# Ten homes in place of four for the half pieces of the weights, as other buffers die

## The edit

Six more homes for a half piece join the four of the ring, each when the buffer that held its memory is no longer read: `kmt` (keys of the memory; from piece `k2`), two homes `w_late` over the cache, values and state of the sampled token (from `gb1`), three homes `w_last` over keys and values of the prompt (`wo1` and the first half of `gu0`). `ff` moves to the place of the prompt's keys and values. Once joined, a home goes round in the same queue, so that the distance between a half and the one that frees its home grows from 4 to 5, 7 and 10. A load into a new home waits for the last reader of the old buffer. The store of C_sample gets a semaphore of its own, on which the loads into `w_late` wait.

```diff
-                     [("kt", [P, KT_TILES, 4, P]), ("v", [P, KT_TILES, 512])])
+                     [("kt", [P, KT_TILES, 4, P]), ("v", [P, KT_TILES, 512])],
+                     [("ff", [P, FT, N]), ("w_last", [P, 3, HW])])
...
                      [("kct", [P, G, 4, P]), ("vc", [P, G, 512]), ("cs", [P, 4, DV]), ("vsel", [P, H, DH])],
-                     [("ff", [P, FT, N])])
+                     [("w_late", [P, 2, HW])])
...
-        self.w_in = [sem(f"w_in{i}") for i in range(RING)]
+        self.homes = [self.w[:, i, :] for i in range(RING)]
+        self.homes += [self.kmt[:].rearrange("p m j t -> p (m j t)")]
+        self.homes += [b["w_late"][:, i, :] for i in range(2)] + [b["w_last"][:, i, :] for i in range(3)]
+        self.w_in = [sem(f"w_in{i}") for i in range(len(self.homes))]
+        self.plan_homes()
...
+    def plan_homes(self):
+
+        joins = {2 * PIECE["k2"]: 4, 2 * PIECE["gb1"]: 5, 2 * PIECE["gb1"] + 1: 6, 2 * PIECE["wo1"]: 7,
+                 2 * PIECE["wo1"] + 1: 8, 2 * PIECE["gu0"]: 9}
+        queue, times, held = [(i, None) for i in range(RING)], {}, []
+        for n in range(2 * len(NAMES)):
+            home, last = (joins[n], None) if n in joins else queue.pop(0)
+            times[home] = times.get(home, 0) + 1
+            held.append((home, times[home], last))
+            queue.append((home, n))
+        self.held = held
+
     def slot(self, p, half):
-        return self.w[:, (2 * p + half) % RING, :]
+        return self.homes[self.held[2 * p + half][0]]
+
+    def wait_slot(self, eng, n):
+
+        home, times, _ = self.held[n]
+        eng.wait_ge(self.w_in[home], 16 * times)
...
+        self.at_joined = step("smp", 5), step("value", 3) + 1
...
     def load_slot(self, s):
 
         sp, p, half = self.nc.sync, s // 2, s % 2
-        if s >= RING:
-            sp.wait_ge(self.s["w_used"], s - RING + 1)
-            if (s - RING) // 2 in self.sampled:
-                sp.wait_ge(self.s["acc_set"], self.sampled.index((s - RING) // 2) + 1)
+        home, times, last = self.held[s]
+        if last is not None:
+            sp.wait_ge(self.s["w_used"], last + 1)
+            if last // 2 in self.sampled:
+                sp.wait_ge(self.s["acc_set"], self.sampled.index(last // 2) + 1)
+        elif home == 4:
+            sp.wait_ge(self.s["s_kq"], 4)
+        elif home in (5, 6):
+            sp.wait_ge(self.s["p_pv"], 2)
+            sp.wait_ge(self.s["cs_out"], 16)
+            sp.wait_ge(self.s["p_o"], 1)
+        elif home > 6:
+            sp.wait_ge(self.s["a_pv"], 4)
...
-            self.out(sp, o["C_sample"], self.cs[:])
+            sp.dma_start(o["C_sample"], self.cs[:]).then_inc(s["cs_out"], 16)
```

More of the change, by code:

```diff
@@ L201, in __init__ @@
         self.plan_steps()
-        names = ("g_ea kq_sq mean_in c_in wif_in xown_in mask_in kc_in cs_in x_sq x_red x_sum x_rs x_gained rs_set rs_rows rs_rowd x_normed mm "
+        names = ("cs_out g_ea kq_sq mean_in c_in wif_in xown_in mask_in kc_in cs_in x_sq x_red x_sum x_rs x_gained rs_set rs_rows rs_rowd x_normed mm "
                  "w_used ev ev_d ones_set acc_set g_mm g_ab g_ln g_rows g_exp g_tr g_trd g_bc g_bcd nrm kq_tr "
@@ L301, in wait @@
         eng.wait_ge(self.s[pair[0]], pair[1])
+    def plan_homes(self):
[8 more added lines that the diff above has]
+        self.held = held
     def slot(self, p, half):
-        return self.w[:, (2 * p + half) % RING, :]
+        return self.homes[self.held[2 * p + half][0]]
+    def wait_slot(self, eng, n):
+        home, times, _ = self.held[n]
+        eng.wait_ge(self.w_in[home], 16 * times)
     def pe_weights(self, p, half):
-        s = 2 * p + half
-        self.nc.tensor.wait_ge(self.w_in[s % RING], 16 * (s // RING + 1))
+        self.wait_slot(self.nc.tensor, 2 * p + half)
     def operand(self, unit, k):
@@ L387, in w_part @@
     def w_part(self, w, p, k):
-        return w[:, (2 * p + k // 4) % RING, (k % 4) * CW:(k % 4 + 1) * CW]
+        if w is self.w:
+            return self.slot(p, k // 4)[:, (k % 4) * CW:(k % 4 + 1) * CW]
+        return w[:, self.held[2 * p + k // 4][0], (k % 4) * CW:(k % 4 + 1) * CW]
     def x_part(self, v, half):
@@ L404, in split_w_act @@
         slot = 2 * p + half
-        act.wait_ge(self.w_in[slot % RING], 16 * (slot // RING + 1))
+        self.wait_slot(act, slot)
         if q == 3:
@@ L610, in plan_steps @@
         self.at = at
+        step = lambda name, i: next(u for u in at if (name, i) in at[u])
+        self.at_joined = step("smp", 5), step("value", 3) + 1
     def up(self, f):
@@ L1377, in sample_product @@
             elif k % 4 == 0:
-                slot = 2 * p + k // 4
-                dve.wait_ge(self.w_in[slot % RING], 16 * (slot // RING + 1))
+                self.wait_slot(dve, 2 * p + k // 4)
             x = self.xr[:, k, 2 * P:2 * P + 1]
@@ L1442, in load_slot @@
         sp, p, half = self.nc.sync, s // 2, s % 2
-        if s >= RING:
-            sp.wait_ge(self.s["w_used"], s - RING + 1)
-            if (s - RING) // 2 in self.sampled:
-                sp.wait_ge(self.s["acc_set"], self.sampled.index((s - RING) // 2) + 1)
+        home, times, last = self.held[s]
[11 more added lines that the diff above has]
+            sp.wait_ge(self.s["a_pv"], 4)
+        to = self.homes[home]
         if p < DOWN:
-            sp.dma_start(self.w[:, s % RING, :], self.t["w_pieces"][p, half]).then_inc(self.w_in[s % RING], 16)
+            sp.dma_start(to, self.t["w_pieces"][p, half]).then_inc(self.w_in[home], 16)
         else:
             n = FT // 2 * P
-            sp.dma_start(self.w[:, s % RING, 0:n], self.t["w_down"][p - DOWN, half]).then_inc(self.w_in[s % RING], 16)
+            sp.dma_start(to[:, 0:n], self.t["w_down"][p - DOWN, half]).then_inc(self.w_in[home], 16)
     def out(self, eng, dst, src):
@@ L1477, in released @@
     def released(self, s):
-        p, half = s // 2, s % 2
+        home, _, before = self.held[s]
+        if before is None:
+            joined = {4: self.first["k0"] + 5, 5: self.at_joined[0], 6: self.at_joined[0]}
+            return joined.get(home, self.at_joined[1])
+        p, half = before // 2, before % 2
         last = max(u for u, x in enumerate(self.units) if x.piece == p and x.kind != "s")
@@ L1484, in sp_unit @@
         sp, s, o, first = self.nc.sync, self.s, self.o, self.first
-        while self.loaded < 2 * len(NAMES) and self.released(self.loaded - RING) <= u:
+        while self.loaded < 2 * len(NAMES) and self.released(self.loaded) <= u:
             self.load_slot(self.loaded)
```

## What the kernel has to compute

```python
D_MODEL = 1024; SEQ = 1024; DEC_BATCH = 8; WINDOWS = (128, 512, 2048); D_FF = 2816

z = jnp.einsum('btd,de->bte', _rmsnorm(x, norm1_g), w_in)      # q, k, v of attention, q, k, v of the memory, gates
o_att, kv = windowed_attention(qa, ka, va)                     # three dilations, 8 heads
h_m, state = mlstm(qm, km, vm, ig, lf)                         # matrix memory
ya = jnp.einsum('bte,ed->btd', o_att, w_att_out)
yb = jnp.einsum('bte,ed->btd', jax.nn.sigmoid(om) * h_m, w_m_out)
mixed = jax.nn.sigmoid(ga) * ya + jax.nn.sigmoid(gb) * yb
x = x + jnp.einsum('btd,de->bte', mixed, w_o)
h = _rmsnorm(x, norm2_g)
ff = jax.nn.silu(h @ w_gate) * (h @ w_up)
return x + ff @ w_down                                         # for the prompt and for 8 sampled tokens, all f32
```

## The kernel as it stood

| | before |
|---|---|
| median of 3 runs | 660.6 us |
| profiled execution | 662.18 us; span of its slowest core (core 5) 660.4 us |
| spans of the eight cores | 645.3 to 660.4 us |
| TensorE matmul busy, core 5 | 604.0 us (91%) |
| VectorE, ScalarE, GpSimd busy | 302.8, 175.8, 144.2 us |
| DMA, core 5 | 108.59 MB, mean 164 GB/s |

### One profiled run, no edit

The page is one execution under the profiler, slowest core; times in us unless marked ns, Lnnn a source line. Parts: engine busy times, 40 slices in busy tenths (PEclk is TensorE's granted clock), DMA queues, the critical chain, the costliest instruction groups (busy, mean ns, idle before and its releaser), DMA issues.

```text
span 660.4 us, 9169 instructions; the slowest of 8 cores (645.3 to 660.4 us)
## 1 busy us (share of the span) xinstructions
PE 604.0 (91%) x3808; PEld 494.6 (75%) x3808; DVE 302.8 (46%) x521; ACT 175.8 (27%) x344; POOL 144.2 (22%) x108
## 2 busy tenths in 40 slices
PE   2687999999999899989999898999898988999998
PEld 2565747787879787775445496988788988999998
DVE  3679963991206365757686926234533120000000
ACT  3543506262244336421110101132530110000000
POOL 3432444566572747410000000000000000000000
PEclk9797999999999999989999968999999989999999
DMA  8920293039309803016484436472058547777895
GB/s 228 329 91 0 72 215 65 0 101 218 65 10 246 202 7 143 1 53 213 179 256 180 148 133 245 144 251 100 35 187 292 174 180 260 281 283 261 271 281 178
DMA packets 19416, 108.59 MB, mean 164 GB/s; under 512 B 2560, under 2 KB 5504, under 8 KB 10112
## 3 DMA queue, kind: packets, MB, share of 16 engines
q1 hardware_dynamic: 19376, 108.02, 53.0%
HBM read 105.37 MB, written 13.64 MB: 180 GB/s over the span
## 4 chain that ended last, share of the span: by engine, by line
PE 63%; DMA 12%; DVE 11%; ACT 5%; POOL 4%; issue 3%; SPq 0%; ACTq 0%; POOLq 0%; DVEq 0%
PE ps L362 30%; DMA w<-i_w_pieces 8%; PE ps L380 7%; PE ps L381 7%; PE ps L382 7%; POOL x_lo L444 2%; DMA xa<-i_xa 2%; DVE acc L1389 2%; PE ps L728 2%; DVE xsq L681 2%; DVE sc L1142 2%; POOL w_lo L420 1%; PE ps L1127 1%; DMA w<-i_w_down 1%; PE ps L1203 1%
## 5 line engine op out<-in xcount | busy, mean ns | idle before, releaser
L380 PE MATMUL ps<-w_hi,x_hi 128*128 128x512 f32 x272 | 113.6, 418 | 17.6 <-POOL x_lo L444 9.9
L444 POOL TENSOR_TENSOR x_lo<-xa,x_hi 128x512 fp32r<-128x512 f32 x68 | 96.3, 1420 | 128.2 <-ACT x_hi L438 128.2
L381 PE MATMUL ps<-w_lo,x_hi 128*128 128x512 f32 x272 | 110.5, 406 | 0.0
L382 PE MATMUL ps<-w_hi,x_lo 128*128 128x512 f32 x272 | 109.6, 403 | 0.0
L362 PE MATMUL ps<-mixed,w 128*128 128x129 f32 x832 | 99.2, 281 | 9.8 <-DMA w<-i_w_pieces 7.1
L362 PEld LDWEIGHTS ps<-mixed,w 128*128 128x128 f32 x832 | 97.3, 196 | 10.9 <-DMA w<-i_w_pieces 8.1
L380 PEld LDWEIGHTS ps<-w_hi,x_hi 128*128 128x128 f32 x272 | 53.1, 195 | 32.8 <-issue 19.2
L362 PE MATMUL ps<-w,xr 128*128 128x512 f32 x176 | 77.6, 595 | 0.0
L438 ACT ACTIVATE x_hi<-xa 128x512 fp32r<-128x512 f32 x68 | 42.3, 630 | 108.3 <-PE ps L382 102.3
L1389 DVE SCALAR_TENSOR_TENSOR acc<-w,xr,acc 128x512 f32<-128x512 f32 x77 | 65.2, 847 | 4.5 <-DMA w<-i_w_pieces 1.8
L382 PEld LDWEIGHTS ps<-w_hi,x_lo 128*128 128x128 f32 x272 | 53.1, 195 | 12.9
(11 more groups left out here) (242 smaller groups left out, 605.4 us busy)
## 6 DMA issues: line engine op xcount, KB each, us to landing
w<-i_w_pieces SPq DMA_DIRECT2D x70, 1024.0 KB, 7.1
w<-i_w_down SPq DMA_DIRECT2D x16, 704.0 KB, 6.4
xa<-i_xa SPq DMA_DIRECT2D x8, 512.0 KB, 18.0
o_cache<-i_cache SPq DMA_DIRECT2D x2, 1020.0 KB
xr<-i_xr SPq DMA_DIRECT2D x1, 1032.0 KB, 17.2
consts<-i_consts SPq DMA_DIRECT2D x1, 900.0 KB, 22.2
o_kv<-v SPq DMA_DIRECT2D x3, 256.0 KB
o_kv<-zt SPq DMA_DIRECT2D x3, 256.0 KB, 2.3
```

What stands on the lines that cost most here:

```text
L380: pe.matmul(out, x_hi, w_hi, start=(k == 0), stop=False)
L381: pe.matmul(out, x_hi, w_lo, start=False, stop=False)
L382: last = pe.matmul(out, x_lo, w_hi, start=False, stop=(k == KD - 1))
L444: pool.tensor_tensor(self.x_lo[q][:, half], self.x_part(v, half), self.x_hi[q][:, half].bitcast(F32), ALU.subtract).then_inc(s["xl_set"], 1)
```

## Measured

Faster: a run takes 1.4% less time than it did.

The changed kernel takes 652.06 us (median of 4 runs, 649.17 to 663.36), the kernel before 660.89 us beside it; the ratio is 0.9858 (95% interval 0.9812 to 0.9905). In some executions the cores of one die are granted less clock and take longer; ratios leave these out, and further down kernels are also compared by cores of about the same mean granted clock.

A forecast was written before the change was run, and what follows sets the result against it. TensorE was taken to set the pace from about 475 us on. Removing its 7.1 and 0.8 us of waits, 7.9 us together, takes core 5 from 660.4 to about 652.5 us; forecast 653 us, between 647 and 659.

The forecast's parts named there:

- Only the waits for half pieces can go, 7.9 us on the slowest core: From about 475 us on core 5: only TensorE's waits go, 7.1 us for half pieces plus 0.8 us for w_down halves.
- A piece takes 8.8 us and asks for 238 GB/s; the loads keep up on average: Gate and up: 32 matmuls of 275 ns per 2 MB piece; loads run at 284 GB/s but sometimes land late.
- Seven to ten halves hide a late load: Ring of half pieces: with seven to ten halves between a load and its reuse, a 10 us load is hidden.
- Fewer pauses may give back a part of the clock: From 480 to 560 us: clock 0.96 costs some 3 us, of which fewer pauses may give back a part.
- No other core overtakes: Across cores: core 0 waits much less and is shorter already, so no other core becomes slower than core 5.
- The rival, a queue held up by the waits for attention's buffers: SyncE's in-order queue: a waiting load delays a wanted piece, about 7 us more, 668 us; slower by over 2% given 0.03.
- a wait or two may stay: Counted against the gain, beside six more loads crowding the attention stretch: a wait or two may remain; no size given.

## Looking back

### Why the time was predicted right, and which steps were not

The prediction was 653 us, between 647 and 659, and 652.1 us was measured.

**The main cause: TensorE no longer waits for weights, which it did for 5.6 us on the mean core.** The eight cores of the profiled execution before waited 3.3 to 8.0 us for half pieces, in 55 pauses; after, none. All other waits of TensorE add up to 43.7 us on the mean core in both, and the mean clocks were 0.9745 and 0.9738. A pause costs some 0.27 us more than its listed idle time: 0.16 us because the overlap of matmuls (one starts each 0.112 us and lasts 0.275 us) runs out, the rest because the first matmuls behind it are slower. That makes 5.6 + 55 / 8 x 0.27 = 7.5 us, and the mean span fell from 651.4 to 644.0 us, by 7.4. That the two agree to 0.1 us is in part chance: cores at the same clock in two later comparisons gained 5 to 7 us. With no home added and everything else of the change kept, the time was 662.6 us against 661.4 before, and waits were back, 0.7 to 5.0 us per core.

**"Only the waits for half pieces can go, 7.9 us on the slowest core": right, but short.** The slowest cores before and after had the same clock, 0.966, and spans of 660.4 and 649.7 us: 10.7 us. Six pauses of 7.9 us in all and 6 x 0.27 us for what is not listed make 9.5; all waits together were 53.5 us in 38 pauses before and 44.8 in 31 after, 8.7 + 7 x 0.27 = 10.6 us. The term of the sum that was too small is the price of one pause. That the time came out at 652.1 for a forecast of 653 has luck in it: the slowest cores happened to have the same clock in both profiled executions, and 0.01 of clock is worth some 5 us. In the comparison beside five homes, where some cores were held down in most executions, the same change took the median only from 669.4 to 667.5 us.

**"A piece takes 8.8 us and asks for 238 GB/s; the loads keep up on average": wrong.** This step took the duration of a matmul for its period. A piece is 64 starts at 0.112 us, 7.16 us, and asks for 293 GB/s. With four homes core 0 received 279 GB/s in the steady part, with a pause every second piece. What fails is the time to land: both halves of a piece are issued 0.9 us apart and are in flight together, the first landed after 5.9 us and the second after 8.2 us (medians of 88 loads each), and the second has about 8.1 us until TensorE reads it. The DMA engines were not at their limit: with ten homes they moved 307 GB/s over 40 us on the slowest core. So the pauses came from the room to issue ahead.

**"Seven to ten halves hide a late load": true, and far more than is needed.** With one home added (`kmt`) no wait was left on seven cores and 0.4 us on the eighth. Cores at a clock of about 0.974 took 649.0 us before, 642.1 us with five homes and 641.4 us with ten; at equal clock both are 6.5 us faster. The trace with five homes shows why one is enough. Loads still go out two at a time, 0.9 us apart, but by the order in which homes are reused a pair is now the second half of one piece and the first half of the next. The quicker of the two, at a median of 5.9 us, is the one that is wanted within about 9 us; the slower, at 8.3 us, is wanted only after two pieces, 14.3 us (both allowances are estimates from the 0.112 us per start). Whether another order of loads would do the same without an added home was not tried. In the changed kernel single halves took up to 20 us to land while the homes filled, and TensorE waited for none. Where only late homes were added, one wait of 0.2 to 2.0 us stayed in `wo0` on five cores: the early home matters for it.

**"Fewer pauses may give back a part of the clock": not seen.** The slowest core had 0.966 before and after. Before, it was granted 0.83 of full speed from 510 to 520 us, behind a pause of 2.85 us for a half piece, and 0.83 from 530 to 540 us, behind the norm (TensorE waits 2.67 us for VectorE there); after, 0.76 and 0.90 from 520 to 540 us, behind the norm alone. The two levels are 2.4 and 1.2 GHz, so both lost some 3.4 us: one dip went, the other grew as long as the two. In the comparison beside five homes, cores that were held down had a mean clock of 0.926 with five or ten homes and 0.932 before; in the two profiled executions the hold lay before 230 us, where the change does nothing, so that this is not shown to come from the pauses.

**"No other core overtakes": wrong, without effect.** Core 5 was the slowest before and core 1 after; each was the one with the least granted clock, 0.966. Which core is slowest is the clock's doing.

**The rival, a queue held up by the waits for attention's buffers, did not come about.** From 400 to 480 us the slowest core moved 169 GB/s after and 143 before, and TensorE waited for no piece. Nor did "a wait or two may stay" come about, on any of the eight cores.

### What to carry to other kernels

Take the start-to-start time of matmuls, not their duration, to compare what a stage asks of the DMA engines with what it gets. Compare the landing time of the later of two loads with the time until it is read, not the mean rate with the mean demand. A short gap that repeats, with DMA engines below the rate they reach elsewhere, can want one more buffer; try one before six. When the metric is the slowest core, compare cores at the same granted clock: an effect of 1% is otherwise hidden behind which core was throttled.

### What the runs showed of the hardware that was not expected

- Span follows granted clock closely: 4.5 to 5.1 us for each 0.01. Mean clocks of cores ran from 0.923 to 0.984 for the kernel before, in the eleven executions that stood beside five and ten homes.
- On a die that was held down, the kernels without pauses were granted still less than the one with pauses: 0.926 with five or ten homes and 0.932 before, as means of 14 to 20 cores between 0.91 and 0.94. The runs before these show the same on cores 0 to 3 (executions under 690 us): 0.958 before and 0.957 with no new home, 0.952 to 0.954 with one to three more. The cause is open.
- The hold is a grant of 0.81 on two neighbouring cores at once, while TensorE is busy throughout. With five homes cores 2 and 3 had 0.81 from 110 to 220 us and core 0 of the same die 0.98; in the first comparison, with one home added, core 0 had it from 540 to 552 us and again, among others, from 620 to 633 us.
- Of two 1 MB loads issued 0.9 us apart, the second took 8.2 us to land and the first 5.9 us (medians of 88 each).
- Neighbouring cores can differ by 20 us in one execution. These are cores of one execution with five homes: cores 2 and 3 are 15 to 27 us behind the three others shown, at a clock some 0.04 to 0.06 lower, with the same program.

```profile
core 0: 639.1 us, clock 0.981
core 1: 647.6 us, clock 0.968
core 2: 662.7 us, clock 0.927
core 3: 666.2 us, clock 0.922
core 4: 639.1 us, clock 0.979
```

- One core read at 360 GB/s for 10 us (core 1 after):

```profile
520.00:530.00 10.00, 6.83 (x43) 6.47 (x42) 3.74 (x11) 3.56 (x5) 0.00 (x0) 0.76 1.01 360
```

  The Trainium skill (HBM Reference, Specifications) gives about 358 GB/s as one core's share when both cores of a pair stream; the row agrees with it. The 293 GB/s that a piece asks for lies below both.
